# Values of two dilated attention groups: projected by columns and turned, or projected straight by tokens

## The chip, the cores and the metric

The kernel runs on one core of a Trainium2 chip. The metric is the device time of one execution in microseconds (us). A core has TensorE (PE, matrix products into the accumulators called PSUM), VectorE (DVE), ScalarE (ACT), GpSimd (POOL) and SyncE (SP), which issues the transfers here. Each engine works through its own list of instructions, and semaphores tie the lists together.

## What is computed

Two stacks of layers on one sequence of 512 tokens, 1024 wide. The first stack has four gated feed-forward blocks, one stick-breaking attention and one linear recurrence. The second has two hybrid layers, h0 and h1. In each, one large projection makes queries, keys, values and gates for three kinds of attention, called A, B and C. The change lies in C, the dilated mixture:

```python
C_GROUPS = ((128, 1), (512, 4), (2048, 16))      # (window, dilation), 4 heads of 64 each
def dilated_group(q, k, v, steps, dil):          # steps = window // dil = 128
    # token t belongs to the subsequence t % dil; a token sees the tokens of
    # its own subsequence at distance 0 to 128 behind it, scaled by 1/8
    s = jnp.where(ok, s, -jnp.inf)
    lse = jax.nn.logsumexp(s, axis=-1)
    o = jnp.exp(s - lse[..., None]) @ v
    return o, lse
# mixture: softmax over the three groups' lse, weighted sum of the three o
```

With 512 tokens, group 1 (dilation 4) has four subsequences of 128 tokens, and group 2 (dilation 16) has sixteen of 32. In both, every token sees all earlier tokens of its own subsequence.

## The kernel before

All large products keep fp32 accuracy by splitting both operands into a high and a low part (fp32r) and adding three products: high by high, high by low, low by high (`COMBOS`). Weights arrive from memory in panels of 1024 rows by 256 columns. SP loads a panel into one of four raw buffers, ACT casts it to the high part (L1175), and DVE subtracts to get the low part (L1664). The activations of a layer lie in SBUF with channels on partitions and tokens along the free dimension: `H[part][:, k, token]`, k = 0 to 7.

There are two forms of product. `product` (L565, matmul at L578) holds 128 weight columns stationary and streams 512 tokens, so the result has channels on partitions: 8 k by 2 column blocks by 3 terms, 48 matmuls of 512 columns. `product_tokens` (L585, matmul at L599) holds 128 tokens stationary and streams the 256 weight columns, so the result has tokens on partitions: 4 token tiles by 8 k by 3 terms, 96 matmuls of 256 columns.

In a hybrid layer the 24 heads (six A, six B, twelve C) run through a pipeline written out by hand in the loops over `i` in each engine's `hybrid`. Step i on PE does, in this order: the transposes of the weights of head i-2 (`turns`, L992), the rest of fill i-1 (`fill_rest`), fill i, the scores of head i+1 (L969 for C group 0, L972 for the other C groups, L976 for A and B), and the values product of head i-2 (L1010 for C, L1014 for A and B). DVE takes the scores of a head out of PSUM with scale and mask (L2141), finds the maximum, and later scales the weights (L2157). ACT takes exponentials (L1498), copies the turned weights (L1492) and copies head outputs (L1560); for the heads of A and B, DVE multiplies the output by its gate (L2196), and ACT (L1245) and DVE (L1830) split it into its two parts. One bank pair of PSUM, banks 6 and 7, serves all fills in turn.

The fills are the projections still to be made, placed between the heads (`L.fills`). Three of them make the values of C: c_v 0 at step 8 for group 0, c_v 256 at step 13 for group 1 and c_v 512 at step 18 for group 2. The first uses `product_tokens`. The other two are of kind "turned": `product`, then two copies on ACT into `rope_x` that put the tokens in the order of the subsequences (L1521), then eight 128x128 transposes on PE in `fill_rest` (L1047), then one copy on ACT into the values tile `L.cv[g]` (L1541).

Queries and keys of groups 1 and 2 are put in the same order when the rotary embedding is applied: POOL (L2412) and DVE (L2049, L2050, L2053) write them with a step. For dilation 16, a tile of 128 tokens then holds four whole subsequences of 32. POOL makes the masks in `dilated_mask`: for group 1 a triangle, for group 2 a triangle cut into blocks of 32 (one fill, one selection over 512 columns, three over 128, L2440, L2448, L2457). The head outputs of groups 1 and 2 go back to plain order when ACT copies them (L1560), and so do their log sums (L1580).

Of the kernel before, what the change touches and what calls it, by code (L numbers as in the profile page):

```python
# [9 lines left out]
ALU = mybir.AluOpType  # L10
# [3 lines left out]
P = 128  # L14
MASKED = -1.0e30
# [40 lines left out]
def build(nc, t, out):  # L56
    S, D = t["x"].shape[1:]
# [17 lines left out]
    with ExitStack() as ctx:  # L75
# [90 lines left out]
        for name, n in (("a_q", 384), ("a_k", 384), ("a_v", 384), ("a_g", 384), ("b_q", 384), ("b_k", 64), ("b_v", 64), ("b_g", 384),  # L166
# [219 lines left out]
        def hybrid_views(layer):  # L386
# [10 lines left out]
            def by_tokens(a):  # L397
# [22 lines left out]
                       6: ("rope", "c_k", 0), 8: ("tokens", "c_v", 0), 9: ("rope", "c_q", 256), 12: ("rope", "c_k", 256),  # L420
                       13: ("turned", "c_v", 256), 15: ("rope", "c_q", 512), 16: ("rope", "c_k", 512), 18: ("turned", "c_v", 512),
                       20: ("merge", "m_g", 0), 21: ("merge", "m_g", D), 23: ("gate", "c_g", 0)}
# [39 lines left out]
            def turned_by_vector(i):  # L462
# [3 lines left out]
            order = [("i_q", 0), ("i_k", 0), ("a_q", 0), ("a_q", 256), ("a_k", 128), ("a_v", 256), ("b_q", 0), ("b_q", 256), ("c_q", 0), ("c_k", 0),  # L466
                     ("c_q", 256), ("c_k", 256), ("c_v", 256), ("c_q", 512), ("c_k", 512), ("c_v", 512)]
            rotated = [u for u in order if u in L.dests]
            stage = f"h{layer}"

            def x_left(name, c0):

                if name == "a_v":
                    return [("av_turned", stage)]
                if name == "c_v":
                    return [("cv_turned", stage, c0)]
                more = [("bv_turned", stage)] if (name, c0) == ("b_q", 256) else []
                return more + [("swapped", stage, name, c0)] + [("rope_cos", stage, name, c0, m) for m in range(len(L.dests[name, c0]))]
# [32 lines left out]
        def tensor(q):  # L511
# [72 lines left out]

            def product_tokens(key, X, x_ready, n):  # L585
# [294 lines left out]
            def hybrid(layer):  # L880
# [137 lines left out]
                def fill(i):  # L1018
                    if i not in L.fills:
                        return  # L1020
                    what, name, c0 = L.fills[i]
                    if what == "tokens":
                        b = product_tokens((stage, name, c0), H, hr, PANEL)
# [3 lines left out]
                    free_pair(b, {"rope": ("roped_in", stage, name, c0), "gate": ("gate", stage, name, c0), "merge": ("merge_gate", stage, name, c0),  # L1027
                                  "turned": ("cv_columns", stage, c0, 1)}[what])

                def fill_rest(i):  # L1030
# [3 lines left out]
                    if (name, c0) == ("b_q", 256):  # L1034
# [5 lines left out]
                        free_pair(b, ("bv", stage))  # L1040
                    if what == "turned":
                        b = base_of["cv_turned", stage, c0] = take_pair()
                        q.wait_ge(*at("cv_columns", stage, c0, 1))
                        for m in range(2):
                            for n in range(NT):
                                o = (b + n // 2) * 512 + (n % 2) * PANEL + m * P
                                mm = e.transpose(flat[:, o:o + P], L.rope_x[:, m, n * P:(n + 1) * P], ident[:, :])  # L1047
                        mm.then_inc(*q.up(s_turn, "cv_turned", stage, c0))
                        free_pair(b, ("cv", stage, c0 // PANEL))

# [112 lines left out]
        def scalar(q):  # L1163
# [262 lines left out]
            def hybrid(layer):  # L1426
# [74 lines left out]
                def fill(i):  # L1501
# [9 lines left out]
                    if what == "tokens":  # L1511
                        q.wait_ge(*at("product", *key))
                        q.wait_ge(*at("head_out", stage, 5))
                        b = base_of.get(key, 0)
                        e.copy(L.cv[0], flat[:, b * 512:(b + 2) * 512].rearrange("p (t c) -> p t c", c=PANEL)).then_inc(*q.up(s_taken, "cv", stage, 0))
                    if what == "turned":
                        dil = (1, 4, 16)[c0 // PANEL]
                        for step in L.x_free(name, c0):
                            q.wait_ge(*at(*step))
                        for m in range(2):  # L1520
                            e.copy(L.rope_x[:, m, :].rearrange("p (r j) -> p r j", r=dil),  # L1521
                                   taken_product(key)[:, m, :].rearrange("p (j r) -> p r j", r=dil)).then_inc(*q.up(s_taken, "cv_columns", stage, c0, m))
                    if what == "merge":
# [3 lines left out]
                def fill_rest(i):  # L1527
                    if i not in L.fills:
                        return
                    what, name, c0 = L.fills[i]  # L1530
                    if (name, c0) == ("b_q", 256):
                        q.wait_ge(*at("bv_turned", stage))
                        b = base_of.get(("bv_turned", stage), 0)
                        e.copy(L.bv, psum[:, b, 0:NT * HD].rearrange("p (n c) -> p n c", n=NT)).then_inc(*q.up(s_taken, "bv", stage))
                    if what == "turned":
                        g = c0 // PANEL
                        q.wait_ge(*at("cv_turned", stage, c0))
                        if g == 2:
                            q.wait_ge(*at("head_out", stage, 15))
                        b = base_of.get(("cv_turned", stage, c0), 0)  # L1540
                        e.copy(L.cv[g], flat[:, b * 512:(b + 2) * 512].rearrange("p (t c) -> p t c", c=PANEL)).then_inc(*q.up(s_taken, "cv", stage, g))  # L1541

                def finish(i):
# [10 lines left out]
                    if h % 2:  # L1554
                        dil = (1, 4, 16)[g]
                        dst, src = L.og[g][:, ti, :], psum[:, 5, :]
# [17 lines left out]
                fence(q, (stage, "heads"))  # L1574
                for g, dil in enumerate((1, 4, 16)):
                    src, dst = psum[0:4, base_of.get(("lse", stage, g), 0), :], L.lse_rows[g]
# [722 lines left out]
        def gpsimd(q):  # L2299
# [98 lines left out]
            def hybrid(layer):  # L2398
# [37 lines left out]
                def dilated_mask(g):  # L2436
# [5 lines left out]
                    if g == 0:  # L2442
# [4 lines left out]
                        return  # L2447
                    m = e.affine_select(out=mk, in_=mk, pattern=[[0, 4], [-1, P]], compare_op=ALU.is_ge, fill=MASKED, base=0, channel_multiplier=1)  # L2448
                    if g == 1:
                        m.then_inc(*q.up(s_pool, "mask", stage, g))  # L2450
                        return
                    m.then_inc(*q.up(s_pool))
                    n_sub = S // 16
                    for u in range(1, P // n_sub):
                        blk = mk.rearrange("p (n c) -> p n c", n=4)[:, :, (u - 1) * n_sub:u * n_sub]
                        q.wait_ge(*q.newest)
                        e.affine_select(out=blk, in_=blk, pattern=[[0, 4], [0, n_sub]], compare_op=ALU.is_gt, fill=MASKED,  # L2457
                                        base=u * n_sub, channel_multiplier=-1).then_inc(*q.up(s_pool, "mask", stage, g))

# [266 lines left out]
```

## Time and profile before

| | us |
|---|---|
| median of 3 runs | 3486.51 |
| lowest and highest of them | 3482.92, 3490.77 |
| profiled execution, its own time | 3494.74 |
| span of the profiled execution | 3493.0 |

The profile shows one execution, from its first to its last instruction. Its own time is taken from outside, so it holds a little more than the span. Times inside the trace are counted from the start of the span. "PEclk" is the mean clock that TensorE was granted in a stretch; 1.00 is its higher level.

### The profile page before, as it was taken

What the parts mean: (1) busy time and instruction counts of PE and PEld (TensorE: products, weight loads), DVE (VectorE), ACT (ScalarE), POOL (GpSimd) and SP (SyncE); (2) the same over time, 40 slices, a digit from 0 to 9 for tenths busy, and PEclk for the clock granted to TensorE, in tenths of its full rate; (3) what the DMA queues carried; (4) which work ended last, traced back from release to release, by engine and by line L of the source; (5) the groups of instructions that cost most, each with busy time, mean ns of one, the idle gap of its engine ahead of it and who ended that gap; (6) DMA issues with size and microseconds to landing.
All of it is one profiled execution on the core that took longest, in us unless ns stands there. A gap on an engine that the chain in (4) does not pass through costs nothing.

```text
span 3493.0 us, 38835 instructions
## 1 busy us (share of the span) xinstructions
PE 3254.6 (93%) x16388; PEld 2685.8 (77%) x16388; DVE 1770.9 (51%) x2510; ACT 1171.0 (34%) x1522; POOL 168.3 (5%) x228
## 2 busy tenths in 40 slices
PE   4999998999999999999799998889989998899998
PEld 3887886788888988897688887666768876667687
DVE  5455544355554533356543335776553458755434
ACT  3222344452222322236532223333442232335322
POOL 0000011120000000001100000000000010000000
PEclk7999999999999999999899999999989998889898
DMA  4455523224554232232122222221213232122121
GB/s 176 159 190 177 173 73 113 93 73 157 180 181 154 99 97 97 88 100 82 49 97 97 97 95 78 80 69 50 78 59 98 74 98 83 49 61 73 61 97 49
DMA packets 286551, 353.72 MB, mean 101 GB/s; under 512 B 9458, under 2 KB 263210, under 8 KB 286378
## 3 DMA queue, kind: packets, MB, share of 16 engines
q1 hardware_dynamic: 286378, 351.23, 31.1%
q8 instruction: 130, 2.13, 0.3%
q14 instruction: 43, 0.35, 0.0%
HBM read 336.00 MB, written 2.10 MB: 97 GB/s over the span
## 4 chain that ended last, share of the span: by engine, by line
PE 79%; DVE 11%; ACT 6%; issue 1%; DMA 1%; POOL 1%; SPq 0%; DVEq 0%; ACTq 0%; POOLq 0%
PE psum L578 55%; PE psum L699 6%; PE psum L1107 3%; PE psum L657 2%; PE psum L599 2%; PE psum L976 2%; PE psum L1014 2%; DVE w_low L1664 1%; PE psum L775 1%; PE psum L992 1%; DVE psum L1792 1%; PE psum L544 1%; DVE h_low L1804 1%; DVE area L2093 1%; PE psum L653 1%
## 5 line engine op out<-in xcount | busy, mean ns | idle before, releaser
L578 PE MATMUL psum<-h_high,w_high 128*128 128x512 f32 (+1 forms) x2496 | 991.1, 397 | 47.5 <-DVE w_low L1664 17.5
L578 PE MATMUL psum<-h_low,w_high 128*128 128x512 f32 (+1 forms) x2496 | 983.7, 394 | 0.0
L578 PE MATMUL psum<-h_high,w_low 128*128 128x512 f32 (+1 forms) x2496 | 982.8, 394 | 0.0
L1664 DVE TENSOR_TENSOR w_low<-raw,w_high 128x2048 fp32r<-128x2048 f32 (+2 forms) x246 | 540.1, 2205 | 319.9 <-ACT w_high L1175 319.7
L1175 ACT CAST w_high<-raw 128x2048 fp32r<-128x2048 f32 (+3 forms) x254 | 464.1, 1841 | 552.7 <-DMA raw<-in_ffn_w_gu 227.6
L578 PEld LDWEIGHTS psum<-h_high,w_high 128*128 128x128 f32 (+1 forms) x2496 | 475.9, 191 | 158.5 <-issue 30.6
L578 PEld LDWEIGHTS psum<-h_high,w_low 128*128 128x128 f32 (+1 forms) x2496 | 475.1, 190 | 102.3
L578 PEld LDWEIGHTS psum<-h_low,w_high 128*128 128x128 f32 (+1 forms) x2496 | 475.4, 190 | 99.3 <-issue 0.5
L578 PE MATMUL psum<-y_high,w_high 128*128 128x512 f32 x592 | 234.6, 396 | 28.5 <-DVE y_low L1830 18.7
L1907 DVE TENSOR_TENSOR area<-area,psum 128x512 f32<-128x512 f32 x88 | 60.2, 684 | 374.6 <-PE psum L578 366.3
L578 PE MATMUL psum<-y_low,w_high 128*128 128x512 f32 x592 | 232.2, 392 | 0.0
L578 PE MATMUL psum<-y_high,w_low 128*128 128x512 f32 x592 | 232.1, 392 | 0.0
L1245 ACT CAST y_high<-area 128x512 fp32r<-128x512 f32 x102 | 62.7, 619 | 470.0 <-DVE area L1907 412.6
L1681 DVE SCALAR_TENSOR_TENSOR mod_acc<-raw,vec,mod_acc 128x1024 f32<-128x1024 f32 x126 | 161.9, 1285 | 67.4 <-DMA raw<-in_mod_w 61.4
L1835 DVE SCALAR_TENSOR_TENSOR xT<-psum,gain_out,xT 128x512 f32<-128x512 f32 (+1 forms) x156 | 90.7, 623 | 207.6 <-PE psum L578 170.4
L578 PEld LDWEIGHTS psum<-y_high,w_high 128*128 128x128 f32 x592 | 112.4, 190 | 53.8 <-ACT y_high L1245 19.5
L657 PE MATMUL psum<-h_high,w_high 128*128 128x256 f32 x448 | 133.9, 299 | 14.4 <-DVE w_low L1664 10.5
L699 PE MATMUL psum<-y_high,w_high 128*128 128x256 f32 x480 | 138.3, 288 | 0.3
L699 PE MATMUL psum<-y_low,w_high 128*128 128x256 f32 x480 | 136.5, 284 | 0.0
L699 PE MATMUL psum<-y_high,w_low 128*128 128x256 f32 x480 | 136.4, 284 | 0.0
L578 PEld LDWEIGHTS psum<-y_low,w_high 128*128 128x128 f32 x592 | 112.6, 190 | 23.7 <-issue 0.5
L578 PEld LDWEIGHTS psum<-y_high,w_low 128*128 128x128 f32 x592 | 112.3, 190 | 23.8
(279 smaller groups left out, 4435.9 us busy)
## 6 DMA issues: line engine op xcount, KB each, us to landing
raw<-in_ffn_w_gu SPq DMA_DIRECT2D x88, 1024.0 KB, 5.7
raw<-in_mod_w SPq DMA_DIRECT2D x72, 1024.0 KB, 5.0
raw<-in_w_in SPq DMA_DIRECT2D x64, 1024.0 KB, 5.2
raw<-in_ffn_w_down SPq DMA_DIRECT2D x32, 1024.0 KB, 7.1
raw<-in_ffn_w_down SPq DMA_DIRECT2D x16, 768.0 KB, 4.8
raw<-in_sb_w_qkv SPq DMA_DIRECT2D x12, 1024.0 KB, 7.4
area<-area SPq DMA_DIRECT2D x92, 128.0 KB, 2.4
raw<-in_lru_w_in SPq DMA_DIRECT2D x10, 1024.0 KB, 5.4
```

The source lines that it names most:

```text
L578: mm = e.matmul(psum[0:width, base + m, :], wv[a][:, at_k, c0:c0 + width], X[b][:, k, :], start=(at_k == 0 and (a, b) == (0, 0)), stop=(at ...
L599: mm = e.matmul(flat[:, o:o + n], X[b][:, k, tt * P:(tt + 1) * P], wv[a][:, k, :], start=(k == 0 and (a, b) == (0, 0)), stop=(k == KD - 1 ...
L657: mm = e.matmul(psum[:, base + m, HALF[h]], wv[a][:, k, m * P:(m + 1) * P], H[b][:, k, HALF[h]], start=first, stop=last)
L699: mm = e.matmul(psum[:, bank, m * S // 2:(m + 1) * S // 2], wv[a][:, at_k, m * P:(m + 1) * P], X[b][:, k, HALF[h]], start=(at_k == 0 and ( ...
L976: m = e.matmul(flat[:, ROW_AT[n]:ROW_AT[n] + P * (n + 1)], L.q_of(kind, ti)[r0:r0 + HD, n * P:(n + 1) * P], L.k_of(kind, h)[:, 0:P * (n + ...
L1014: m = e.matmul(psum[r0:r0 + HD, OUT, kt * P:S], L.v_of(kind, h, kt), L.PT[:, COL_AT[kt]:COL_AT[kt] + S - P * kt], start=kt == 0, stop=kt = ...
L1107: mm = e.matmul(psum[:, base + m, :], wv[x][:, k, m * P:(m + 1) * P], Y[y][:, k, :], start=(k == k0 and (x, y) == (0, 0)), stop=(k == k1 - ...
L1175: e.copy(w_high[x % NW][:, :n], raw[raw_at[m]][:, :n]).then_inc(*q.up(s_high, "w_high", x))
L1245: e.copy(Y[0][:, k, :], src).then_inc(*q.up(s_act, "y_high", stage, j))
L1664: e.tensor_tensor(w_low[raw_at[m]][:, :n], raw[raw_at[m]][:, :n], w_high[x % NW][:, :n].bitcast(F32), ALU.subtract).then_inc(*q.up(s_low, ...
L1681: g = e.scalar_tensor_tensor(mod_acc[:, :], w, c, mod_acc[:, :], ALU.mult, ALU.add)
L1835: return e.scalar_tensor_tensor(dst, src, gain_out[:, j:j + 1], dst, ALU.mult, ALU.add)
```

## The change

The values of groups 1 and 2 are made by `product_tokens`, too. To get the tokens in subsequence order, the stationary operand of a tile takes every fourth token (`rearrange("p (j r) -> p r j", r=4)`), so its 128 fp32 values per partition lie 16 bytes apart. The copies into `rope_x`, the eight transposes and their copy are left out; ACT makes one copy of the result into `L.cv[g]`.

Group 2 now uses the same order as group 1: a tile holds the tokens with one remainder by 4, which are four subsequences of dilation 16 that alternate. Its queries, keys, outputs and log sums are stepped by 4 in place of 16. Its mask must let a token see only every fourth earlier place of its tile. POOL builds it from the identity by five shifted additions and four scale operations.

```diff
+        STRIDE_OF = (1, NT, NT)                      # NT = 4
-                       13: ("turned", "c_v", 256), ... 18: ("turned", "c_v", 512),
+                       13: ("tokens", "c_v", 256), ... 18: ("tokens", "c_v", 512),
             def dilation(name, c0):
-                return (1, 4, 16)[c0 // PANEL] if name in ("c_q", "c_k") else 1
+                return STRIDE_OF[c0 // PANEL] if name in ("c_q", "c_k") else 1
 # product_tokens
+                            rows = X[b][:, k, tt * P:(tt + 1) * P] if dil == 1 else X[b][:, k, :].rearrange("p (j r) -> p r j", r=dil)[:, tt, :]
-                            mm = e.matmul(flat[:, o:o + n], X[b][:, k, tt * P:(tt + 1) * P], wv[a][:, k, :],
+                            mm = e.matmul(flat[:, o:o + n], rows, wv[a][:, k, :],
 # tensor: fill_rest
-                    if what == "turned":
-                        b = base_of["cv_turned", stage, c0] = take_pair()
-                        q.wait_ge(*at("cv_columns", stage, c0, 1))
-                        for m in range(2):
-                            for n in range(NT):
-                                o = (b + n // 2) * 512 + (n % 2) * PANEL + m * P
-                                mm = e.transpose(flat[:, o:o + P], L.rope_x[:, m, n * P:(n + 1) * P], ident[:, :])
...
 # scalar: fill
                     if what == "tokens":
                         q.wait_ge(*at("product", *key))
-                        q.wait_ge(*at("head_out", stage, 5))
+                        g = c0 // PANEL
+                        if g != 1:
+                            q.wait_ge(*at("head_out", stage, 5 if g == 0 else 15))
-                        e.copy(L.cv[0], ...)
+                        e.copy(L.cv[g], ...)
-                    if what == "turned":
-                        for m in range(2):
-                            e.copy(L.rope_x[:, m, :].rearrange("p (r j) -> p r j", r=dil),
-                                   taken_product(key)[:, m, :].rearrange("p (j r) -> p r j", r=dil))...
 # scalar: fill_rest
-                        e.copy(L.cv[g], flat[:, b * 512:(b + 2) * 512].rearrange("p (t c) -> p t c", c=PANEL))...
 # gpsimd: dilated_mask, group 2, after its fill with 0
-                    m = e.affine_select(out=mk, in_=mk, pattern=[[0, 4], [-1, P]], ...)
-                    for u in range(1, P // n_sub):
-                        e.affine_select(out=blk, in_=blk, pattern=[[0, 4], [0, n_sub]], ...)
+                    x, y = mk[:, 0:2 * P], mk[:, 2 * P:4 * P]
+                    e.tensor_copy(x[:, 0:P], ident[:, :])
+                    for shift in (4, 8, 16, 32, 64):
+                        q.wait_ge(*q.newest)
+                        e.tensor_tensor(y[:, 0:P], x[:, 0:P], x[:, shift:shift + P], ALU.add)
+                        x, y = y, x
+                    for u in (0, 1, 3, 2):
+                        q.wait_ge(*q.newest)
+                        m = e.tensor_scalar(mk[:, u * P:(u + 1) * P], x[:, 0:P], -1.0, -MASKED, ALU.add, ALU.mult)
```

The two panels also leave the order in which `rope_x` is handed on, so that later rope copies and merge gates on ACT no longer wait for the transposes.

## Rows read from the trace of the kernel before

**Rows 1.** The page, part 1: busy us, share of the span, instructions.

```profile
PE 3254.6 (93%) x16388; PEld 2685.8 (77%) x16388; DVE 1770.9 (51%) x2510; ACT 1171.0 (34%) x1522; POOL 168.3 (5%) x228
```

**Rows 2.** The page, part 4: the chain that ended last, by engine and by line.

```profile
PE 79%; DVE 11%; ACT 6%; issue 1%; DMA 1%; POOL 1%; SPq 0%; DVEq 0%; ACTq 0%; POOLq 0%
PE psum L578 55%; PE psum L699 6%; PE psum L1107 3%; PE psum L657 2%; PE psum L599 2%; PE psum L976 2%; PE psum L1014 2%; DVE w_low L1664 1%; PE psum L775 1%; PE psum L992 1%; DVE psum L1792 1%; PE psum L544 1%; DVE h_low L1804 1%; DVE area L2093 1%; PE psum L653 1%
```

**Rows 3.** Busy time by stretch: c_v 256 in h0, after it, after h1's.

```profile
core 0: us, PE busy (x) PEld busy (x) DVE busy (x) ACT busy (x) POOL busy (x), PEclk, DMA share, GB/s
2447.50:2458.50 11.00, 11.00 (x51) 8.91 (x49) 10.44 (x16) 4.68 (x10) 1.30 (x1) 1.00 0.31 95
2458.50:2470.00 11.50, 10.13 (x72) 8.11 (x72) 4.96 (x13) 5.37 (x14) 0.00 (x0) 1.00 0.30 93
...
3130.10:3143.20 13.10, 11.73 (x73) 9.57 (x73) 4.92 (x12) 5.37 (x14) 0.00 (x0) 0.87 0.25 80
```

**Rows 4.** Timeline of PE, h0, c_v 256: start, length, engine, line, count, [idle before].

```profile
2447.50 0.47 PE L578 MATMUL psum<-h_high,w_high 128*128 128x512 f32 x1
...
2458.58 1.82 PE L969 MATMUL psum<-area 64*128 64x128 f32 x14
...
2463.46 1.04 PE L1047 MATMUL psum<-ident,area 128*128 128x128 f32 x8
2465.86 1.83 PE L969 MATMUL psum<-area 64*128 64x128 f32 x14 [1.37 <-DVE area L2141]
```

**Rows 5.** Timeline of PE: c_v 0 in h0 and what follows; stick-breaking.

```profile
2379.02 0.36 PE L599 MATMUL psum<-w_high,h_high 128*128 128x256 f32 x1
...
2390.69 2.42 PE L976 MATMUL psum<-y_plain 64*128 64x128 f32 x8
...
710.90 0.75 PE L775 MATMUL psum<-sb_parts,neg_parts 128*128 128x384 f32 x4
```

**Rows 6.** Groups by line and shape, ACT: count, busy us, mean ns, idle before.

```profile
L1492 ACT COPY area<-psum 128x1024 f32<-128x1024 f32 x24 | 24.3, 1012 | 58.6 <-PE psum L992 58.6
L1492 ACT COPY area<-psum 128x512 f32<-128x512 f32 x16 | 9.6, 597 | 13.1 <-PE psum L992 12.8
```

**Rows 7.** Single lines, ACT and DVE: ns minimum, median, maximum; first and last start.

```profile
L1560 ACT COPY area<-psum x8: 994/1030/1070, 2521.2 to 3248.8; 128x512 f32<-128x512 f32 x8
...
L2049 DVE TENSOR_TENSOR area<-area,rope_c x18: 683/684/1179, 2198.6 to 3179.0; 128x512 f32<-128x512 f32 x18
```

**Rows 8.** Timeline of DVE and ACT, h0, beside the transposes of c_v 256.

```profile
2462.74 0.69 DVE L2196 TENSOR_TENSOR y_plain<-y_plain,psum 128x512 f32<-128x512 f32 x1 [4.21 <-PE psum L1014]
2464.12 0.69 DVE L1830 TENSOR_TENSOR y_low<-y_plain,y_high 128x512 fp32r<-128x512 f32 x1 [0.69 <-ACT y_high L1245]
2464.73 1.08 DVE L2141 SCALAR_TENSOR_TENSOR area<-psum,mod_acc 128x896 f32<-128x896 f32 x1
...
2463.47 0.62 ACT L1245 CAST y_high<-y_plain 128x512 fp32r<-128x512 f32 x1 [3.62 <-DVE y_plain L2196]
```

**Rows 9.** Timeline of PE and of DVE, h0, after c_v 512.

```profile
2518.01 1.04 PE L1047 MATMUL psum<-ident,area 128*128 128x128 f32 x8
2519.01 1.16 PE L972 MATMUL psum<-area 64*128 64x128 f32 x8
...
2518.27 0.69 DVE L2141 SCALAR_TENSOR_TENSOR area<-psum,inv 128x512 f32<-128x512 f32 x1 [1.29 <-PE psum L992]
```

**Rows 10.** Timeline of POOL, h0: rope products, group 2's mask; its reader on DVE.

```profile
2367.61 1.27 POOL L2412 TENSOR_TENSOR area<-area,rope_c 128x512 f32<-128x512 f32 x1 [15.49 <-DMA area<-area]
...
2501.24 1.28 POOL L2412 TENSOR_TENSOR area<-area,rope_c 128x512 f32<-128x512 f32 x1 [10.47 <-issue]
2502.45 0.52 POOL L2440 MEMSET mod_acc<- 128x512 f32 x1
...
2503.95 2.83 POOL L2457 TENSOR_SCALAR_AFFINE_SELECT mod_acc<-mod_acc 128x128 f32<-128x128 f32 x3
...
2522.38 0.69 DVE L2141 SCALAR_TENSOR_TENSOR area<-psum,mod_acc 128x512 f32<-128x512 f32 x1 [0.83 <-PE psum L992]
```

More of the change, by code:

```diff
@@ L420, in hybrid_views @@
                        6: ("rope", "c_k", 0), 8: ("tokens", "c_v", 0), 9: ("rope", "c_q", 256), 12: ("rope", "c_k", 256),
-                       13: ("turned", "c_v", 256), 15: ("rope", "c_q", 512), 16: ("rope", "c_k", 512), 18: ("turned", "c_v", 512),
+                       13: ("tokens", "c_v", 256), 15: ("rope", "c_q", 512), 16: ("rope", "c_k", 512), 18: ("tokens", "c_v", 512),
                        20: ("merge", "m_g", 0), 21: ("merge", "m_g", D), 23: ("gate", "c_g", 0)}
@@ L466, in hybrid_views @@
             order = [("i_q", 0), ("i_k", 0), ("a_q", 0), ("a_q", 256), ("a_k", 128), ("a_v", 256), ("b_q", 0), ("b_q", 256), ("c_q", 0), ("c_k", 0),
-                     ("c_q", 256), ("c_k", 256), ("c_v", 256), ("c_q", 512), ("c_k", 512), ("c_v", 512)]
+                     ("c_q", 256), ("c_k", 256), ("c_q", 512), ("c_k", 512)]
             rotated = [u for u in order if u in L.dests]
@@ L474, in x_left @@
                     return [("av_turned", stage)]
-                if name == "c_v":
-                    return [("cv_turned", stage, c0)]
                 more = [("bv_turned", stage)] if (name, c0) == ("b_q", 256) else []
@@ L583, in product, with product_tokens @@
                 return base
-            def product_tokens(key, X, x_ready, n):
+            def product_tokens(key, X, x_ready, n, dil=1):
                 i, w, total = w_views(*key)
@@ L1022, in fill @@
                     if what == "tokens":
-                        b = product_tokens((stage, name, c0), H, hr, PANEL)
+                        b = product_tokens((stage, name, c0), H, hr, PANEL, STRIDE_OF[c0 // PANEL])
                         free_pair(b, ("cv", stage, c0 // PANEL))
@@ L1026, in fill @@
                     b = columns(name, c0, (P,) if (name, c0) == ("b_g", 256) else (P, P))
-                    free_pair(b, {"rope": ("roped_in", stage, name, c0), "gate": ("gate", stage, name, c0), "merge": ("merge_gate", stage, name, c0),
-                                  "turned": ("cv_columns", stage, c0, 1)}[what])
+                    free_pair(b, {"rope": ("roped_in", stage, name, c0), "gate": ("gate", stage, name, c0), "merge": ("merge_gate", stage, name, c0)}[what])
                 def fill_rest(i):
@@ L1512, in fill @@
                         q.wait_ge(*at("product", *key))
-                        q.wait_ge(*at("head_out", stage, 5))
+                        g = c0 // PANEL
+                        if g != 1:
+                            q.wait_ge(*at("head_out", stage, 5 if g == 0 else 15))
                         b = base_of.get(key, 0)
-                        e.copy(L.cv[0], flat[:, b * 512:(b + 2) * 512].rearrange("p (t c) -> p t c", c=PANEL)).then_inc(*q.up(s_taken, "cv", stage, 0))
-                    if what == "turned":
-                        dil = (1, 4, 16)[c0 // PANEL]
-                        for step in L.x_free(name, c0):
-                            q.wait_ge(*at(*step))
-                        for m in range(2):
-                            e.copy(L.rope_x[:, m, :].rearrange("p (r j) -> p r j", r=dil),
-                                   taken_product(key)[:, m, :].rearrange("p (j r) -> p r j", r=dil)).then_inc(*q.up(s_taken, "cv_columns", stage, c0, m))
+                        e.copy(L.cv[g], flat[:, b * 512:(b + 2) * 512].rearrange("p (t c) -> p t c", c=PANEL)).then_inc(*q.up(s_taken, "cv", stage, g))
                     if what == "merge":
@@ L1534, in fill_rest @@
                         e.copy(L.bv, psum[:, b, 0:NT * HD].rearrange("p (n c) -> p n c", n=NT)).then_inc(*q.up(s_taken, "bv", stage))
[L1535 to L1541, printed above, removed]
                 def finish(i):
@@ L1554, in finish @@
                     if h % 2:
-                        dil = (1, 4, 16)[g]
+                        dil = STRIDE_OF[g]
                         dst, src = L.og[g][:, ti, :], psum[:, 5, :]
@@ L1574, in hybrid @@
                 fence(q, (stage, "heads"))
-                for g, dil in enumerate((1, 4, 16)):
+                for g, dil in enumerate(STRIDE_OF):
                     src, dst = psum[0:4, base_of.get(("lse", stage, g), 0), :], L.lse_rows[g]
@@ L2447, in dilated_mask @@
                         return
-                    m = e.affine_select(out=mk, in_=mk, pattern=[[0, 4], [-1, P]], compare_op=ALU.is_ge, fill=MASKED, base=0, channel_multiplier=1)
                     if g == 1:
-                        m.then_inc(*q.up(s_pool, "mask", stage, g))
+                        e.affine_select(out=mk, in_=mk, pattern=[[0, 4], [-1, P]], compare_op=ALU.is_ge, fill=MASKED, base=0, channel_multiplier=1).then_inc(
+                            *q.up(s_pool, "mask", stage, g))
                         return
-                    m.then_inc(*q.up(s_pool))
-                    n_sub = S // 16
-                    for u in range(1, P // n_sub):
-                        blk = mk.rearrange("p (n c) -> p n c", n=4)[:, :, (u - 1) * n_sub:u * n_sub]
+                    x, y = mk[:, 0:2 * P], mk[:, 2 * P:4 * P]
+                    e.tensor_copy(x[:, 0:P], ident[:, :]).then_inc(*q.up(s_pool))
+                    for shift in (4, 8, 16, 32, 64):
                         q.wait_ge(*q.newest)
-                        e.affine_select(out=blk, in_=blk, pattern=[[0, 4], [0, n_sub]], compare_op=ALU.is_gt, fill=MASKED,
-                                        base=u * n_sub, channel_multiplier=-1).then_inc(*q.up(s_pool, "mask", stage, g))
+                        e.tensor_tensor(y[:, 0:P], x[:, 0:P], x[:, shift:shift + P], ALU.add).then_inc(*q.up(s_pool))
+                        x, y = y, x
+                    for u in (0, 1, 3, 2):
+                        q.wait_ge(*q.newest)
+                        m = e.tensor_scalar(mk[:, u * P:(u + 1) * P], x[:, 0:P], -1.0, -MASKED, ALU.add, ALU.mult)
+                        m.then_inc(*q.up(s_pool))
+                    q.mark("mask", stage, g)
                 for i in range(len(L.heads) + 2):
```

2 lines of the change are left out of this document (removed).

## The prediction, made before the change was run

> **What bounds the kernel now.** I read the first part of the page, then the chain of waits. PE is busy 3254.6 of 3493.0 us [rows 1], and the chain that ended last lies on PE for 79% of the span, on DVE for 11%, on ACT for 6% and on POOL for 1% [rows 2]. So an instruction that PE needs longer for is paid in full unless PE was about to wait, and work taken off PE is worth nothing where PE then waits for something else. The change touches four short places: the value panels c_v 256 and c_v 512, in both hybrid layers. I therefore read PE's timeline there. The granted clock is 1.00 in these stretches, and all engines but PE have room: ACT is busy 4.68 of 11.00 us beside the first panel [rows 3].
>
> **The product itself.** Before, a panel is 48 matmuls of 512 columns. The one at 2447.50 is over when the next group starts at 2458.58, which is 11.08 us [rows 4]; the other three show the same within 0.02 us, so four cost 44.3 us. After, a panel is 96 matmuls of 256 columns with the tokens stationary. The kernel does just that for group 0 already: from 2379.02 to 2390.69, that is 11.67 us, or 0.120 us a matmul and 0.15 us around them [rows 5]. At that pace four panels take 46.7 us: 2.3 us more than now. This part is sure, since count, width and type are equal; only the address step of the stationary operand differs.
>
> **The step of the stationary operand.** In group 0 each weight load reads 128 neighbouring fp32 values per partition; after the change it reads 128 values 16 bytes apart, 384 loads in all (4 panels of 96). No row shows a weight load with a step. A plain load lies behind the matmul before it: in the stick-breaking stage three matmuls of 384, 256 and 128 columns, each with its load, are issued in about 0.36 us (four in 0.75 less the last one's 0.39), 0.47 ns a column, so a load fits behind 128 columns and takes at most about 0.060 us [rows 5]. With a step it may take up to 0.12 us and cost nothing.
>
> What a step costs elsewhere is in the rows of three engines. ACT's plain copy takes 597 ns for 512 elements and 1012 ns for 1024, so 0.811 ns an element and 182 ns fixed [rows 6]; the copy of head outputs, which writes with a step of 16 bytes in group 1 and 64 in group 2, takes 994 to 1070 ns for 512, at the median 1030, so 1.66 ns an element, and DVE's rope product goes from 683 ns to at most 1179 ns when it writes with a step [rows 7]. POOL's rope product takes 1.27 us without a step and 1.28 with one [rows 10]. POOL needs some 2.5 ns an element anyway (1.27 us over 512) and does not get slower; ACT and DVE, which need about 1 ns or less, do, to 1.7 to 1.95 ns. That looks less like "a step doubles the time" than like a floor of about 1.7 ns for each value that lies apart. These are writes, and a load is a read: the transfer is an assumption, the weakest in this sum. Three ways to carry it over:
> - the floor: 128 times 1.66 is 0.212 us a load, longer than the 0.12 us that hides it. A matmul then comes each 0.212 us, a panel takes 96 x 0.212 + 0.15 = 20.5 us, four take 82.0, and the change costs 37.7 us;
> - the extra alone, 1.66 - 0.81 = 0.85 ns a value on top of 0.060 us: 0.168 us a load, 16.3 us a panel, 65.1 for four: 20.8 us more;
> - the ratio, 1.66/0.81 = 2.05 times 0.060: 0.123 us, in effect hidden: 2.3 to 3.5 us more.
> Upper end: DVE's 1179 ns with the same 182 fixed is 1.95 ns a value, 0.249 us a load, 24.1 us a panel: 52 us more. Lower end: no cost of the step. I take the floor, because it is the only one of the three that also fits POOL's row.
>
> The Trainium skill, "SBUF — State Buffer", in its note on cachelines (section "Door 1: The DMA port swizzle"), says that an SBUF line has 16 bytes, that an access which crosses to a new line pays, and that two hits a line are needed for full pace; with 16 bytes from value to value each load would have one hit a line, which speaks against this change, though the same note calls a step of up to four fp32 free, by which the sum would be 2.3 us. ACT's copies with a step, none under 994 ns, agree with the first and not with the second [rows 7]. The Trainium skill, "TensorE: Matmul & The Clock Gate", section "LDWEIGHTS", puts a load at columns divided by 1.2, so an estimate of 107 ns for 128; doubled, that would be 0.21 us and 38 us in sum even by the ratio, but the 0.060 us above shows these loads to be quicker [rows 5].
>
> **The transposes that go.** Each panel loses 8 transposes on PE, 1.04 us in the row. At c_v 256 they begin at 2463.46, and then PE still stands 1.37 us until 2465.86 [rows 4]. What it waits for comes from the head before: DVE multiplies that head's output at 2462.74, ACT casts it at 2463.47, DVE takes the rest at 2464.12, and only then, 2464.73 plus 1.08, takes the scores that free the bank [rows 8]. None of this waits for the transposes, so without them PE stands 2.4 us in place of 1.4. At c_v 512 the transposes begin at 2518.01 and the next scores at 2519.01; these need DVE's read of the scores before, which runs from 2518.27 for 0.69 us, to 2518.96 [rows 9]. Again nothing is gained. The second layer repeats both. I take 0; the bound on the other side is transposes and wait gone together, 2 x 2.4 + 2 x 1.0 = 6.8 us.
>
> **The copies, the order and the mask.** ACT makes one copy of the products instead of two, and not the one behind the transposes; it has room beside the product, and the score chain above does not pass through these copies, so 0. If that cover were gone, one copy of 128x1024, 1.0 us by ACT's row, would show four times. Rope and output copies of group 2 step by 4 where they stepped by 16: both steps are in rows 6 and 7 at like prices, so 0. ACT's later copies no longer wait for the transposes, which ended long before. SP's queue keeps all its transfers in order. On POOL the mask of group 2 becomes one fill, one copy, five adds and four scale operations of 128x128, each waiting for the one before. The fill ends at about 2502.97, and the mask is read by DVE at 2522.38 [rows 10]: 19.4 us. Priced high, five adds at 1.28 (the 128x512 product) and the other five at 0.95 (2.83 over 3) give 11.1 us, so it is in time, and POOL has nothing else behind it until the heads end. While POOL fills, DVE's neighbour work may slow by some tenths; I allow 1 us a layer in the range.
>
> **Clock.** In the second layer the stretch with the 1.37 us wait has a mean granted clock of 0.87 against 1.00 elsewhere [rows 3]; a longer wait may bring such a spell to the first layer too, or a shifted grid may take it away. 11.73 us of PE work there against 10.13 in the like stretch of the first layer prices it at 1.6 us, up or down. I put 0.
>
> **Sum.** The profiled execution took 3494.74 us, its span 3493.0; the median of the runs is 3486.51, 8.2 lower. Own time plus 37.7 is 3532.4; against the median, which the result will be held to, 3524.2. I predict 3524 us. A measurement of this kernel tells changes from about 0.2%, 7 us.
>
> **The rivals.**
> - *Load floor shows* (forecast): 3524, within 3512 to 3538. For it: POOL's unchanged row beside ACT's and DVE's slower ones. Against: those are writes.
> - *Part of it shows*: the extra alone, 3507.
> - *Load stays hidden*: 0.120 us a matmul, 3486.5 + 2.3 = 3489, no change that can be told. For it: the 0.060 us of a plain load leaves room for a doubling; it decides as long as a load stays under 0.12 us. The free step of four fp32 in the Trainium skill's SBUF page would be this case.
> - *The transposes were on the path after all* (the other side): if the score bank is freed earlier once ACT's and PE's detour is gone, at 2463.5 and 2518.0 and their twins, and the loads are hidden, the gain is 6.8 - 2.3 = 4.5 us, 3482. It passes 0.2% only if the slow-clock spell goes too (6.1) and the median falls low. Against it: rows 8 show every link of the wait, and none is a transpose.
>
> **How the numbers follow.** Floor 0.47, part 0.08, hidden 0.40, transposes 0.05. So slower by over 0.2%: 0.55; within: 0.40; faster: 0.05. The point is the likeliest case. The range, 3484 to 3538, runs from the hidden case less 5 us of scatter and clock to the dearest load; its ends leave out about 1 in 10 to 2 in 10. The forecast's own range is 3512 to 3538.
>
> **What would show it.** In the profile after: the tokens' matmuls, 384 more of them, at 0.21 us start to start in the four dilated panels against 0.120 in group 0; panels of 20 us; PE's wait before the next scores grown from 1.4 to 2.4 us at c_v 256 and new, about 1 us, at c_v 512; no wait of DVE for POOL's mask. The prediction is wrong if those panels take 11.7 us, which is the hidden case, or if the scores after them start earlier relative to the values before them.

## The result and the profile after

The median of four runs is 3530.68 us (3526.82 to 3535.84), beside 3484.82 us (3482.92 to 3490.77, four runs) for the kernel before: a ratio of 1.0128, 95% interval 1.0104 to 1.0153. The change costs 45.9 us; 3524 was predicted, with 3512 to 3538 for the case that was taken as likeliest. The profiled execution took 3535.84 us, its span is 3533.8.

Part 1 of the page of the kernel after answers to [rows 1]:

```profile
span 3533.8 us, 39147 instructions
PE 3288.5 (93%) x16548; PEld 2732.2 (77%) x16548; DVE 1771.4 (50%) x2510; ACT 1166.7 (33%) x1514; POOL 171.8 (5%) x240
```

PE has 160 matmuls more (192 by tokens added, so 384 in place of 192 in the four panels, and 32 transposes gone), and PEld, its weight loads, 46 us more. The busy times of DVE, ACT and POOL differ by at most 4.3 us. The next view is the timeline of PE in h0, with the columns of [rows 4], which it answers to; the first three lines are a panel's first matmuls.

```profile
2450.80 0.48 PE L601 MATMUL psum<-w_high,h_high 128*128 128x256 f32 x1
2451.12 0.40 PE L601 MATMUL psum<-w_high,h_low 128*128 128x256 f32 x1
2451.35 0.40 PE L601 MATMUL psum<-w_low,h_high 128*128 128x256 f32 x1
...
2473.38 1.83 PE L971 MATMUL psum<-area 64*128 64x128 f32 x14
2477.43 0.98 PE L994 MATMUL psum<-ident,area 128*128 128x128 f32 x7
...
2480.66 1.82 PE L971 MATMUL psum<-area 64*128 64x128 f32 x14 [2.24 <-DVE area L2121]
...
2484.82 0.48 PE L578 MATMUL psum<-h_high,w_high 128*128 128x512 f32 x1
...
2518.88 0.48 PE L601 MATMUL psum<-w_high,h_high 128*128 128x256 f32 x1
...
2541.46 1.16 PE L974 MATMUL psum<-area 64*128 64x128 f32 x8
2545.06 1.16 PE L974 MATMUL psum<-area 64*128 64x128 f32 x8 [0.84 <-DVE area L2121]
```

The panel of c_v 256 runs from 2450.80 to 2473.38, 22.58 us where it was 11.08 [rows 4]; that of c_v 512 takes 22.58 as well, and h1's two the same (3135.43 to 3158.01 and 3206.95 to 3229.53). Four times 11.50 is 46.0 us, beside the 45.9 between the medians. The interval of the ratio leaves 36 to 53 us. The two profiled spans lie only 40.8 us apart, because stretches that the change does not touch differ too: from the product behind c_v 512 in h0 to the panel of c_v 256 in h1, 597.1 us passed before at a mean granted clock of 0.92, and 587.5 after at 0.94. The chain of waits of the same kernel (start, length, engine, line, count) gives the spacing: 96 matmuls on the path in 22.41 us, so 0.2334 us from one to the next.

```profile
2451.04 22.41 PE psum L601 x96
2519.12 22.41 PE psum L601 x96
```

Behind this panel nothing is gained or lost: from its end to the next product 11.44 us pass (2473.38 to 2484.82), as 11.45 did before (2458.58 [rows 4] to 2470.03, the next product of the kernel before):

```profile
2470.03 0.48 PE L578 MATMUL psum<-h_high,w_high 128*128 128x512 f32 x1
```

Behind c_v 512 it is 6.52 us (2541.46 to 2547.98), and 6.51 before. The transposes of the values are gone, and PE waits 2.24 us for the scores' bank instead of 1.37 [rows 4]. In h1 the same stretch takes 14.50 us (3158.01 to 3172.51) where it took 13.07 before (3130.14 to 3143.21, the last window of [rows 3]), at a mean granted clock of 0.78 where it was 0.87; the experiments come back to that.

DVE and ACT in the timeline after, which answer to [rows 8]: the same four links, in the same places from each other.

```profile
2477.54 0.69 DVE L2176 TENSOR_TENSOR y_plain<-y_plain,psum 128x512 f32<-128x512 f32 x1 [15.74 <-PE psum L1016]
2478.26 0.62 ACT L1237 CAST y_high<-y_plain 128x512 fp32r<-128x512 f32 x1 [3.76 <-DVE y_plain L2176]
2478.91 0.69 DVE L1810 TENSOR_TENSOR y_low<-y_plain,y_high 128x512 fp32r<-128x512 f32 x1 [0.68 <-ACT y_high L1237]
2479.52 1.08 DVE L2121 SCALAR_TENSOR_TENSOR area<-psum,mod_acc 128x896 f32<-128x896 f32 x1
```

And the mask of group 2, in the timeline of POOL and of its reader DVE, which answers to [rows 10]: it is made between 2517.26 and 2524.83 and read at 2548.43.

```profile
2517.26 0.52 POOL L2420 MEMSET mod_acc<- 128x512 f32 x1
2517.85 0.29 POOL L2434 COPY mod_acc<-ident 128x128 f32<-128x128 f32 x1
2518.22 4.49 POOL L2437 TENSOR_TENSOR mod_acc<-mod_acc 128x128 f32<-128x128 f32 x5
2522.80 2.03 POOL L2441 TENSOR_SCALAR mod_acc<-mod_acc 128x128 f32<-128x128 f32 x4
...
2548.43 0.69 DVE L2121 SCALAR_TENSOR_TENSOR area<-psum,mod_acc 128x512 f32<-128x512 f32 x1 [0.85 <-PE psum L994]
```

### The profile page after: what moved, and what is told of

It is laid out like the page before. It is cut to its first block, busy times and chain, and to the rows that moved or that the text cites. A ratio compares the mean times of both kernels' runs of the same rounds, so it can differ in the third digit from the quotient of the medians.

```text
span 3533.8 us, 39147 instructions
## 1 busy us (share of the span) xinstructions
PE 3288.5 (93%) x16548; PEld 2732.2 (77%) x16548; DVE 1771.4 (50%) x2510; ACT 1166.7 (33%) x1514; POOL 171.8 (5%) x240
## 4 chain that ended last, share of the span: by engine, by line
PE 79%; DVE 11%; ACT 6%; issue 1%; DMA 1%; POOL 1%; SPq 0%; DVEq 0%; ACTq 0%; POOLq 0%
PE psum L578 52%; PE psum L701 6%; PE psum L601 5%; PE psum L1099 3%; PE psum L659 2%; PE psum L978 2%; PE psum L1016 2%; DVE w_low L1644 2%; PE psum L777 1%; PE psum L994 1%; DVE psum L1772 1%; PE psum L544 1%; DVE h_low L1784 1%; DVE area L2073 1%; DVE small L2071 1%
## 5 line engine op out<-in xcount | busy, mean ns | idle before, releaser
L578 PE MATMUL psum<-h_high,w_high 128*128 128x512 f32 x2432 | 965.0, 397 | 47.3 <-DVE w_low L1644 17.6
L578 PE MATMUL psum<-h_low,w_high 128*128 128x512 f32 x2432 | 957.5, 394 | 0.0
L578 PE MATMUL psum<-h_high,w_low 128*128 128x512 f32 x2432 | 956.5, 393 | 0.0
L578 PEld LDWEIGHTS psum<-h_high,w_high 128*128 128x128 f32 x2432 | 462.7, 190 | 155.0 <-issue 30.6
L578 PEld LDWEIGHTS psum<-h_high,w_low 128*128 128x128 f32 x2432 | 462.1, 190 | 98.7
L578 PEld LDWEIGHTS psum<-h_low,w_high 128*128 128x128 f32 x2432 | 462.7, 190 | 96.0 <-issue 0.5
```

The costliest lines, as they stand in the source:

```text
L578: mm = e.matmul(psum[0:width, base + m, :], wv[a][:, at_k, c0:c0 + width], X[b][:, k, :], start=(at_k == 0 and (a, b) == (0, 0)), stop=(at ...
```

## Experiments

Ten kernels. The first six change only the matmul of `product_tokens` in the kernel after, the seventh to the tenth stand by themselves. A time with a ratio is the median of 10 or 12 runs; a time without one is a single run.

**1. plain_load: the step taken out.** The four panels keep their 96 matmuls, but the stationary operand holds neighbouring tokens, so the values of groups 1 and 2 come in the wrong order.

```diff
-rows = X[b][:, k, tt * P:(tt + 1) * P] if dil == 1 else X[b][:, k, :].rearrange("p (j r) -> p r j", r=dil)[:, tt, :]
+rows = X[b][:, k, tt * P:(tt + 1) * P]
```

> The two dilated value panels are made with neighbouring tokens in a tile, as in group 0, so the values of groups 1 and 2 sit in the wrong order; all else of the change stays. Theory A (the stepped weight load alone sets the pace): matmuls 0.120 us apart, 11.67 us a panel in place of 22.58, so 4 x 10.9 = 43.6 us less than the changed kernel, about 3487 us, within 0.2% of the kernel before. Rival D (the order, the mask or the single copy on ACT also cost): panels of 11.67 us, but the total stays over 3492, by 0.2% or more above before.

Measured: 3496.62 us, ratio to before 1.0027 (1.0013 to 1.0041); the matmuls come 0.120 us apart and a panel takes 11.68 us. So the step is the cause, and the product by tokens costs what was predicted for it, 4 x 0.60 us. The total, though, is higher than that: by the ratio 9.4 us (4.5 to 14.3; by the medians of the same comparison 5.5) in place of 2.4. In the windows of this kernel, the first is the panel, the second and third the stretches behind c_v 256 in h0 and h1 (columns as in [rows 3]).

```profile
core 0: us, PE busy (x) PEld busy (x) DVE busy (x) ACT busy (x) POOL busy (x), PEclk, DMA share, GB/s
2453.00:2463.00 10.00, 10.00 (x86) 10.00 (x85) 9.72 (x16) 4.38 (x10) 1.31 (x1) 1.00 0.29 99
2464.10:2477.10 13.00, 10.76 (x64) 8.72 (x64) 4.93 (x12) 4.40 (x12) 0.00 (x0) 0.87 0.26 81
3127.70:3142.10 14.40, 12.15 (x64) 9.96 (x64) 4.92 (x12) 4.40 (x12) 0.00 (x0) 0.76 0.23 73
```

The granted clock falls behind the panel, and 13.06 and 14.50 us pass where the undisturbed stretch has 11.45. Runs 9 and 10 ask why.

**2 to 4. step8, step12, step64: the step's size.** In `product_tokens`, for the four panels:

```diff
+# step8:  8 bytes from value to value
+rows = X[b][:, k, :].rearrange("p (h j r) -> p h r j", h=2, r=2)[:, tt // 2, tt % 2, :]
+# step12: 12 bytes
+rows = X[b][:, k, 0:3 * P].rearrange("p (j r) -> p r j", r=3)[:, tt % 3, :]
+# step64: 64 bytes, over four channel blocks, k4 = k // 4 * 4
+rows = X[b][:, k4:k4 + 4, :].rearrange("p k (j r) -> p r (k j)", r=16)[:, 4 * tt, :]
```

> The stationary operand of the dilated panels takes every second token, 8 bytes apart (values of groups 1 and 2 in the wrong order). Theory A (a floor of about 1.82 ns for each value that lies apart, whatever the step): still 0.233 us a matmul, total as the changed kernel, 3531. Theory B (a price for each 16-byte line): 64 lines in place of 128, 0.117 us a load, hidden behind the matmul: 0.120 us apart, about 3487.

> Every third token, 12 bytes apart (wrong order, and some tokens twice). Theory A (floor for each value): 0.233 us a matmul. Theory B (price for each 16-byte line): 96 lines of 1.82 ns, 0.175 us a matmul, panels of about 17 us, total about 3509. A third way (free as long as the step is under 16 bytes): 0.120 us, about 3487.

> Every sixteenth value, 64 bytes apart, over four channel blocks (wrong values in groups 1 and 2). Theories A and B: as 16 bytes, 0.233 us a matmul, 3531. Rival (the price grows with the distance): more than 0.24 us a matmul and a total over 3536.

Start times in the timelines of PE: first step8,

```profile
2452.14 0.28 PE L601 MATMUL psum<-w_high,h_high 128*128 128x256 f32 x1
2452.26 0.29 PE L601 MATMUL psum<-w_high,h_low 128*128 128x256 f32 x1
2452.38 0.28 PE L601 MATMUL psum<-w_low,h_high 128*128 128x256 f32 x1
```

then step12,

```profile
2450.10 0.34 PE L601 MATMUL psum<-w_low,h_high 128*128 128x256 f32 x1
2450.28 0.34 PE L601 MATMUL psum<-w_high,h_high 128*128 128x256 f32 x1
2450.45 0.34 PE L601 MATMUL psum<-w_high,h_low 128*128 128x256 f32 x1
```

and step64.

```profile
2455.84 0.39 PE L602 MATMUL psum<-w_low,h_high 128*128 128x256 f32 x1
2456.07 0.38 PE L602 MATMUL psum<-w_high,h_high 128*128 128x256 f32 x1
2456.29 0.39 PE L602 MATMUL psum<-w_high,h_low 128*128 128x256 f32 x1
```

The lengths overlap (matmuls are pipelined); the distance of the starts is what to read. Over a whole panel, the median of these distances and their mean (first to last start over 95); the total of plain_load is a median of 10 runs, that of the change of 4, the others are single runs:

| bytes from value to value | 16-byte lines a load touches | us from matmul to matmul | ns a line | total, us |
|---|---|---|---|---|
| 4 (plain_load) | 32 | 0.120 to 0.121 | hidden | 3496.62 |
| 8 | 64 | 0.120 to 0.122 | hidden, or at most 1.9 | 3498.18 |
| 12 | 96 | 0.174 to 0.176 | 1.82 | 3513.21 |
| 16 (the change) | 128 | 0.233 to 0.234 | 1.82 | 3530.68 |
| 64 | 128 | 0.221 to 0.223 | 1.74 | 3533.76 |

Not the values count (always 128), and not the distance (16 and 64 bytes are alike), but how many 16-byte lines the load passes: 96 and 128 lines have one price, 1.82 ns. By it 64 lines take 0.117 us, which the matmul's 0.120 just covers, and 32 lines 0.058, which does not go against the bound of 0.060 from the stick-breaking stage [rows 5]. The Trainium skill, "SBUF — State Buffer", in the note on cachelines (section "Door 1: The DMA port swizzle"), has the 16-byte line and the price of each crossing, and the table agrees: 1.82 ns a line. Its other sentence, that a step of four fp32 is free, disagrees: at just that step a load takes 0.2334 us. That two hits a line give full pace can't be seen here, since 8 bytes stay hidden either way.

**5 and 6. wide512, narrow128: load and matmul, sum or maximum?** The stepped loads of the change with twice and with half the columns; for the four panels:

```diff
+# wide512: o, kk = (base + tt // 2) * 512, min(k, KD - 2)
+e.matmul(flat[:, o:o + 2 * n], rows, w[a][:, kk * n:(kk + 2) * n], ...)
+# narrow128: m = P
+e.matmul(flat[:, o:o + m], rows, wv[a][:, k, 0:m], ...)
```

> The stepped loads stay, each matmul streams 512 columns in place of 256 (the second half is other weights, results meaningless). Theory A/B (load and matmul overlap, the longer one sets the pace): a plain 512-column matmul comes each 0.227 us, the load each 0.233, so still about 0.233 us apart, panels of 22.6 us, total 3531. Rival C (a stepped load does not overlap with the matmul before it, the times add): 0.233 - 0.107 + 0.213 = 0.34 us apart, 32.7 us a panel, about 3571.

> The stepped loads stay, each matmul streams 128 columns in place of 256 (half of the values is left out). Theory A/B (overlap, the load sets the pace): 0.233 us apart as before, 3531. Rival C (the times add): 0.233 - 0.053 = 0.180 us apart, 17.4 us a panel, about 3510.

Windows inside the c_v 256 panel of h0, first wide512, then narrow128 with two windows behind its panel, which ends at 2468.91 (a count takes in what overlaps the edges):

```profile
2452.00:2462.00 10.00, 10.00 (x44) 10.00 (x44) 9.68 (x16) 4.68 (x10) 1.31 (x1) 1.00 0.31 103
```

```profile
2447.00:2457.00 10.00, 10.00 (x44) 10.00 (x44) 9.72 (x16) 4.29 (x10) 1.26 (x1) 0.72 0.29 98
2469.00:2475.20 6.20, 6.20 (x18) 3.94 (x19) 0.00 (x0) 1.01 (x1) 0.00 (x0) 0.50 0.53 169
2475.30:2483.30 8.00, 5.76 (x46) 4.90 (x45) 4.92 (x12) 3.39 (x11) 0.00 (x0) 1.00 0.00 0
```

The same count in both: 0.235 to 0.238 us from matmul to matmul with 512 columns, 0.234 with 128, 0.2334 with 256. The two overlap and the longer sets the pace; with 512 columns, which before came 0.23 us apart (48 in 11.08), this load is all but covered. In narrow128 PE is shown busy throughout the panel, and the granted clock is yet 0.72 in this window: it is 1.00 up to 2451.3 and 0.50 from there to the panel's end. The pace did not follow it: the stepped loads come 0.2333 us apart ahead of 2451.3 and 0.2334 behind, so here the load's time is not that of the granted clock. The totals are 3534.56 and 3541.35 us.

**7. moving_step: the step on the other operand.** In the kernel before, the streamed tokens of c_v 256 and c_v 512 are read with a step of 16 and 64 bytes, so that PE puts them in order itself and ACT copies plainly.

```diff
+dst = dst.rearrange("p (r j) -> p r j", r=dil)
+moving = moving.rearrange("p (j r) -> p r j", r=dil)
 mm = e.matmul(dst, wv[a][:, at_k, c0:c0 + width], moving, ...)
-e.copy(L.rope_x[:, m, :].rearrange("p (r j) -> p r j", r=dil), taken_product(key)[:, m, :].rearrange(...))
+e.copy(L.rope_x[:, m, :], taken_product(key)[:, m, :])
```

> The kernel before, but its column products of c_v 256 and c_v 512 stream the tokens in the order of the subsequences (the moving operand steps 16 bytes for group 1 and 64 for group 2), and ACT copies without reordering; the result is complete. If the floor of 1.82 ns a value holds for the moving operand too: 512 x 1.82 = 0.93 us a matmul, 48 of them 44.8 us a panel in place of 11.08, four panels 135 us more, about 3620. If only the stationary operand pays: 3485, as before.

Windows inside the two panels of h0:

```profile
2448.00:2458.00 10.00, 10.00 (x24) 4.44 (x22) 9.71 (x16) 4.30 (x10) 1.26 (x1) 1.00 0.29 96
2516.00:2526.00 10.00, 10.00 (x25) 4.78 (x24) 8.20 (x14) 3.72 (x10) 1.67 (x2) 1.00 0.00 0
```

The starts lie 0.461 us apart at 16 bytes and 0.433 at 64 (0.23 before): 0.90 and 0.85 ns a value, half of a load's 1.82 and 1.74. The total is 3525.09 us. My number for it, 0.93 us, missed by a factor of two: the price of a load does not carry over to the streamed operand. Why the streamed one pays half, and why 64 bytes are 5 to 6% cheaper than 16 in both, stays open.

**8. order_mask: the order and the mask alone.** The kernel before, with group 2 in the order by 4 and the new mask.

```diff
-return (1, 4, 16)[c0 // PANEL] if name in ("c_q", "c_k") else 1
+return (1, 4, 4)[c0 // PANEL] if name in ("c_q", "c_k") else 1     # and so in the three other places
+# and the mask of the change in dilated_mask
```

> The kernel before with the new order (every fourth token) and the new mask for group 2, values still by columns and transposes. My theory (order and mask are hidden): within 0.2% of before, 3482 to 3490. Rival D (the mask on POOL or the order costs): slower by more than 7 us, with DVE waiting for POOL's mask or PE for DVE beside it.

Measured: 3488.79 us, ratio 1.0009 (0.9995 to 1.0023). Nothing that can be told from no change.

**9. plain_kept: eight transposes for nothing.** plain_load lost more than its product explains, and its granted clock fell. One theory was that the transposes which the change takes away, though PE's wait does not hang on them, had kept PE at work before the wait. So here eight transposes of another tile stand in plain_load at the old place; no one reads what they make.

```diff
+if what == "tokens" and c0:                       # fill_rest of plain_load
+    b = take_pair()
+    for m in range(2):
+        for n in range(NT):
+            o = (b + n // 2) * 512 + (n % 2) * PANEL + m * P
+            e.transpose(flat[:, o:o + P], xT[:, m, n * P:(n + 1) * P], ident[:, :])
```

> As the run with plain loads (values in the wrong order), with eight transposes of other data kept on PE where the old ones stood, their result unused. Theory E (the run with plain loads came out at 1.0027 and not at the 1.0007 that its longer product gives, because PE without the transposes stands 2.2 us and the granted clock falls after c_v 256 more often): the stretch from the end of that product to the next one is back at 11.4 to 13 us from 13.1 and 14.5, and the ratio to before is 1.0007 to 1.0015. Rival F (something else of the change costs some 5 us): ratio stays near 1.0027.

Measured: 3487.80 us, ratio 1.0003 (0.9991 to 1.0015): nothing that can be told from the kernel before. The totals alone do not settle the theory, since plain_load's interval begins at 1.0013, below this one's end. The traces say more: the two profiled spans lie 4.9 us apart, and 4.7 of it is in the stretches behind c_v 256. The windows behind c_v 256 in h0 and h1, which answer to the second and third of plain_load:

```profile
2465.70:2477.10 11.40, 10.03 (x72) 8.10 (x72) 4.92 (x12) 4.41 (x12) 0.00 (x0) 1.00 0.29 92
3125.40:3136.80 11.40, 10.03 (x72) 8.07 (x72) 4.93 (x12) 4.41 (x12) 0.00 (x0) 1.00 0.29 93
```

More matmuls in less time, at a clock of 1.00 in both layers. One profile could be luck. Here is this stretch, from the end of the panel to the next product, in every trace of this study (h0, h1, in us):

| kernel | transposes there | wait, us | stretch h0 | stretch h1 |
|---|---|---|---|---|
| before | yes | 1.37 | 11.45 | 13.07 |
| order_mask | yes | 1.37 | 11.44 | 11.45 |
| moving_step | yes | 1.37 | 11.45 | 11.45 |
| plain_kept | yes | 1.37 | 11.45 | 11.46 |
| late_low (run 10) | yes | 0.31 | 10.38 | 10.38 |
| after | no | 2.24 | 11.44 | 14.50 |
| plain_load | no | 2.24 | 13.06 | 14.50 |
| step8 | no | 2.24 | 14.63 | 14.62 |
| step12 | no | 2.24 | 13.07 | 13.07 |
| step64 | no | 2.24 | 14.66 | 14.66 |
| wide512 | no | 2.24 | 11.45 | 13.07 |
| narrow128 | no | 2.24 | 14.46 | 14.49 |

With the transposes 9 of 10 stretches are undisturbed. Of the 14 without them, narrow128's two do not bear on this: there the clock was down already in the panel and is back at 1.00 before the wait of 2.24 us, which begins at 2476.95, and behind it (windows of run 6), so the loss lies ahead of the wait. Of the other 12, 2 are undisturbed and the rest have lost 1.6 to 3.2 us. The work that left gave no time back, and mostly the clock fell. The missing transposes and the longer wait go together in all these kernels, so which of the two the clock goes by is not shown.

**10. late_low: the wait itself shortened.** The chain of [rows 8] puts the low part of a head's output before the scores that PE waits for. Here, in the kernel before, DVE takes the next scores first.

```diff
-split_low(stage, j, j, gates[:, ti, :])
+late_low.append(lambda: split_low(stage, j, j, gates[:, ti, :]))   # run after the next row_max and weights
```

> The kernel before; DVE takes the low part of a gated head output after it has taken the next scores and scaled the weights, not ahead of them, so scores no longer wait for ACT's cast and DVE's subtraction. If PE's waits before the scores come from that chain, as I read them: five places a layer (waits of 1.4 to 3.2 us) lose up to 1.4 us each, about 7 us a layer, 14 us in all: 3471, ratio 0.996. Rival (another link, such as the weights or ACT's exponentials, ends just as late): waits move to other lines and the time stays within 0.2%.

Measured: 3486.42 us, ratio 1.0004 (0.9996 to 1.0013): no gain. The 14 us that were expected did not come. Its timeline of PE shows the wait at c_v 256 gone down as meant (third line); the waits at two heads ahead of it are 1.91 us, where the kernel before has 3.19 and again 1.91:

```profile
2418.10 4.55 PE L976 MATMUL psum<-y_plain 64*128 64x128 f32 x8 [1.91 <-DVE area L2141]
2429.31 1.83 PE L969 MATMUL psum<-area 64*128 64x128 f32 x14 [1.91 <-DVE area L2141]
...
2467.93 1.82 PE L969 MATMUL psum<-area 64*128 64x128 f32 x14 [0.31 <-DVE area L2141]
```

At the second head DVE in its turn waits for PE's transposes of the weights (L992), which end at 2427.39, and then has a copy and the scores to do before PE goes on at 2429.31:

```profile
2427.43 0.42 DVE L2167 COPY area<-psum 128x256 f32<-128x256 f32 x1 [1.28 <-PE psum L992]
2427.77 1.48 DVE L2141 SCALAR_TENSOR_TENSOR area<-psum,area 128x1280 f32<-128x1280 f32 x1
```

There another order on DVE brings nothing. Over both layers PE's waits for DVE's reads of the scores (L2141) fall from 24.2 to 21.5 us only, and these 2.7 us do not show in the total. No kernel of this study beats the one before.

## Why the prediction was right, step by step

- *The step of the stationary operand*: right in its mechanism (the step makes a load longer than the matmul that covers it, each matmul then comes at the load's pace), its term too small. It had 0.212 us a load, 20.5 us a panel and 37.7 in all; measured are 0.2334, 22.58 and 46.0. Its own upper end, 24.1 us a panel, held it. Two things were wrong in its reason. The price is one for each 16-byte line, not a floor for each value that lies apart; at a step of 16 bytes every value has a line of its own, so the two give one sum, but at 12 bytes the floor would give the same 0.212 us, and 0.174 to 0.176 came. And the transfer from writes to reads, called the weakest link, held only roughly: 1.66 ns for ACT's writes, 1.82 for a load, 0.90 for the streamed operand. That it came so near is in part luck (see below the list).
- *The hidden case*: refuted by the pace of the change itself. step8 shows where it is true, at half the step.
- *The part that shows*, 0.168 us a load: refuted, as is any sum of load and matmul (wide512 and narrow128).
- *The product itself*, 11.67 against 11.08 us a panel: plain_load measured 11.68.
- *The transposes worth nothing*: confirmed as to their place. The wait grew by 0.87 us at c_v 256 (about 1.0 predicted) and appeared with 0.84 at c_v 512 (about 1 predicted), and the stretches of the first layer are as long as before, within 0.01 us. The rival that had them on the path is out.
- *Copies, order and mask at 0*: order_mask shows no cost that can be told. The mask's ten operations behind its fill took 7.0 us (11.1 was the high price).
- *Clock at 0*: the one place where the reasoning said too little. It allowed 1.6 us up or down for a longer wait, as if one were as likely as the other. The traces of plain_load and plain_kept, and the table of stretches, show a lean: without the transposes the clock fell in 10 of 12, at 1.6 to 3.2 us each. In the profile after that is 1.4 us more than in the one before, so it weighs little beside 46.0. In plain_load's profile it is 4.7 us, beside the 7.0 (2.1 to 11.9) that its ratio leaves beyond its product.
- *Sum*: 3486.51 + 37.7 gave 3524; with the measured 46.0, and the 3484.82 of the same comparison, it gives 3530.8, and 3530.68 came. An agreement to 0.1 us is luck, with an interval of 36 to 53 us and spans 40.8 us apart; the 46.0 us in the four panels are what is certain.

The transfer has a row against it that the prediction does not use. In the kernel before, ACT's copies into `rope_x` (L1521) read PSUM with a step of 16 and 64 bytes, and they take no longer than plain copies of that shape (597 ns [rows 6]):

```profile
L1521 ACT COPY area<-psum x8: 586/588/591, 2458.8 to 3189.5; 128x512 f32<-128x512 f32 x8
```

So "none under 994 ns" holds for those of ACT's copies that write with a step, not for those that read with one. By this one stepped read, of PSUM and by another engine, the load would have stayed hidden. The prediction took the writes, and the runs bore it out.

## What to carry to other kernels

Price a strided stationary operand of TensorE by the 16-byte lines that it passes and compare it with the matmul beside it: here a stationary load of 128 lines took 0.233 us, which 256 columns (0.120 us) did not cover and 512 (0.237 us with this load, 0.229 without) all but covered. A step that saves transposes is worth only what those transposes cost on the path, and these cost nothing, because PE stood behind them anyway. When work is taken out in front of a wait, look at the granted clock behind it in several traces before the wait is called free.

## What was not expected of the hardware

- The two operands of a matmul pay differently for the same step: 1.82 ns a value at 16 bytes for the stationary, 0.90 for the streamed one.
- A step of 64 bytes is a little cheaper than one of 16 (0.222 against 0.2334 us a load).
- narrow128, whose PE and weight loads are both shown busy all the time, had a granted clock of 0.61 in its c_v 256 panel of h0 and 0.55 in that of c_v 512. The two levels are 1.2 and 2.4 GHz, so most of both panels ran at the lower one, and the pace of the stepped loads stayed the same: 0.2333 us at the higher level and 0.2334 at the lower.
- ACT's copies out of PSUM pay for a step in what they write (1030 ns for 512 values, 16 or 64 bytes apart) and not for one in what they read (588 ns).
